# The first norm in two steps: scale rows first, weight chunk 0 multiplied without the shift, shift rows loaded behind two weight blocks

**Trace summary.** One profiled execution on the slowest core, in us unless ns is written; L12 is line 12 of the kernel. 1 busy time (PEld: TensorE's weight loads), 2 busy tenths in 40 slices (PEclk: granted clock), 3 DMA queues, 4 the chain that ended last, 5 costly groups with the idle time before them and its releaser, 6 DMA issues. The chain is left out here.

```text
span 2265.6 us, 23976 instructions
## 1 busy us (share of the span) xinstructions
PE 1974.7 (87%) x8056; PEld 1235.6 (55%) x8056; DVE 1562.4 (69%) x2947; ACT 1023.5 (45%) x2157; POOL 620.4 (27%) x559
## 2 busy tenths in 40 slices
PE   5999899777777888899989988788888879889998
PEld 4986666222222333379866634334333326878987
DVE  6977786766667676578877776667777755565654
ACT  4344355444444444445444554444454444544443
POOL 0000044533434444100003444444444430310000
PEclk9999999999999999999999999999999999999999
DMA  8886699999999999886669999999999995333553
GB/s 325 294 324 216 245 412 392 419 421 421 422 421 421 422 421 421 341 319 241 224 244 373 420 418 421 420 422 421 421 416 421 421 422 193 112 133 136 179 193 132
DMA packets 112396, 761.24 MB, mean 336 GB/s; under 512 B 12832, under 2 KB 13600, under 8 KB 26128
## 3 DMA queue, kind: packets, MB, share of 16 engines
q0 software_dynamic: 76480, 548.94, 58.4%
q1 hardware_dynamic: 34832, 207.74, 24.8%
q10 hardware_dynamic: 960, 3.01, 0.4%
HBM read 758.60 MB, written 1.05 MB: 335 GB/s over the span
## 5 line engine op out<-in xcount | busy, mean ns | idle before, releaser
L974 PE MATMUL pair<-uv,p_diag 128*128 128x512 f32 x1352 | 659.4, 622 | 160.8 <-ACT p_diag L2267 160.1
L1656 DVE CUSTOM_DVE_ANT_0 uv<-uv,p_h 128x1024 f32<-128x1024 f32 x338 | 413.7, 1225 | 252.7 <-DMA uv<-in_peer_uv,p_idx 251.4
L552 POOL DMA_INDIRECT uv<-in_peer_uv,p_idx x338 | 386.7, 1144 | 582.9 <-PE pair L974 434.1
L974 PEld LDWEIGHTS pair<-uv,p_diag 128*128 128x128 f32 x1352 | 242.4, 193 | 548.0 <-ACT p_diag L2267 330.3
L1242 DVE TENSOR_TENSOR ring_low<-ring,ring_high 128x2048 fp32r<-128x2048 f32 x144 | 328.8, 2297 | 116.4 <-ACT ring_high L2072 115.4
L2259 ACT ACTIVATE p_act<-p_dot 128x1 f32<-128x1 f32 x512 | 103.3, 202 | 620.5 <-DVE p_dot L1656 616.9
L2072 ACT ACTIVATE ring_high<-ring 128x2048 fp32r<-128x2048 f32 x144 | 271.6, 1908 | 182.2 <-DMA ring<-in_ret_w_in 51.3
L697 PE MATMUL pair<-hT_high,ring_high 128*128 128x256 f32 x960 | 286.5, 298 | 1.3 <-ACT b_cgT L2159 1.2
L697 PE MATMUL pair<-hT_low,ring_high 128*128 128x256 f32 x960 | 271.9, 283 | 0.0
L974 PE MATMUL pair<-uv_high,p_diag 128*128 128x512 f32 x464 | 224.5, 614 | 36.4 <-ACT p_diag L2267 36.2
L697 PE MATMUL pair<-hT_high,ring_low 128*128 128x256 f32 x896 | 253.9, 283 | 0.0
(11 more groups left out here) (399 smaller groups left out, 2733.0 us busy)
## 6 DMA issues: line engine op xcount, KB each, us to landing
ada<-in_ada_w SPq DMA_DIRECT2D x50, 512.0 KB, 6.0
ring<-in_ret_w_in SPq DMA_DIRECT2D x24, 1024.0 KB, 7.0
ring<-in_sgu_w_in SPq DMA_DIRECT2D x24, 1024.0 KB, 6.6
ring<-in_w_up SPq DMA_DIRECT2D x16, 1024.0 KB, 4.8
ring<-in_w_down SPq DMA_DIRECT2D x16, 1024.0 KB, 4.8
mod<-in_ada_w SPq DMA_DIRECT2D x30, 512.0 KB, 6.4
ring<-in_peer_w_query SPq DMA_DIRECT2D x12, 1024.0 KB, 7.9
ring<-in_sgu_w_out SPq DMA_DIRECT2D x12, 1024.0 KB, 5.8
```

The lines of the kernel that those rows point to most:

```text
L552: nc.gpsimd.indirect_dma_start(uv_rows[SLOT[l][s]].rearrange("p a d -> p (a d)"), None, experts, bass.IndirectOffsetOnAxis(ap=p_idx[:, k:k ...
L974: mm = nc.tensor.matmul(acc[:, half, :], p_diag[:, n % DIAGS, :], v[:, half * 512:(half + 1) * 512], start=(k == 0), stop=(k == PICKS - 1))
L1656: V.tensor_tensor_reduce(out=u, in0=u, in1=p_h[:, s // PICKS, :], scale=1.0, scalar=0.0, op0=ALU.mult, op1=ALU.add, accum_out=p_dot[:, n % ...
```

**Starting point.**

- median of 3 runs: 2269.21 us (2264.98 to 2269.32)
- the profiled execution: 2267.35 us, its span 2265.6 us, mean granted TensorE clock 0.983
- busy in the span: PE 1974.7 us (87%), DVE 1562.4 us (69%), ACT 1023.5 us (45%), POOL 620.4 us (27%)
- DMA: 761.24 MB, mean 336 GB/s; 419 GB/s in the stretch from 10 to 20 us
- waits of 28 to 80 us on TensorE: PE pair L716 for DVE hT_low L1252 3.6 us (1); PEld pair L716 for DVE ring_low L1242 3.7 us (1)

**Task.**

```python
c_act = jax.nn.silu(c)
for layer in range(DEPTH):
    mod = c_act @ ada_w[layer] + ada_b[layer]
    sh1, sc1, g1, sh2, sc2, g2 = jnp.split(mod, 6, axis=-1)
    h = modulate(rmsnorm(x, norm_mix[layer]), sh1, sc1)     # rmsnorm(x) * gain * (1 + sc1) + sh1
    ...
    y = retention_mixer(h, ...)                             # starts with proj = h @ w_in, w_in 1024 x 6144
    x = x + g1[:, None, :] * y
    h = modulate(rmsnorm(x, norm_ffn[layer]), sh2, sc2)
    x = x + g2[:, None, :] * peer_ffn(h, ...)
x = rmsnorm(x, norm_final)
# then second_block(x, ...): attention and convolution, memory attention, MLP
```

**Change tried.** The row blocks of `ada_w` are loaded as separate scale and shift rows (0.5 MB each): the scale rows with `x` first, then weight blocks 0 and 1, then the shift rows, then block 2. `first_cols` of the scale is made first; `hT` is made from it without the shift, and chunk 0 is multiplied by it. Then VectorE sums the first 512 columns of the shift rows (TensorE takes the other 512 by small matmuls), ScalarE makes all of `r_full` and `hT_high` a second time with the shift, VectorE `hT_low` again, and chunks 1 to 11 use that. TensorE multiplies the shift with chunk 0's weights (`shift_products`, 64 matmuls of two columns), and VectorE adds the result to chunk 0's sum before it is rotated (`add_first_shift`). ScalarE, not VectorE, now writes `r_full`. The load of the first later `ada` rows and of the decay table waits for the shift's sums.

```diff
@@ -159,7 +159,7 @@
         return [("hT", n, t, g) for t, g in (sorted(ALL, key=lambda p: p[1]) if n in BY_HALVES else ALL)]
     def mods(*vs):
         return [("mod", v, half) for v in vs for half in range(2)]
-    out = turned(0) + [("first_mod", v) for v in range(2)] + mods(2, 3, 4) + [("ret_s", h) for h in range(RET_HEADS)] + mods(5) + [("ygT", b) for b in range(8)] + mods(6)
+    out = turned(0) + [("first_mod", v) for v in range(2)] + [("first_shift",)] + mods(2, 3, 4) + [("ret_s", h) for h in range(RET_HEADS)] + mods(5) + [("ygT", b) for b in range(8)] + mods(6)
     for l in range(2):
         hT = turned(1 + 2 * l)
         out += hT
@@ -256,6 +256,8 @@
         hs = hp[0]
         col = sb("col", [P, 89])
         first_cols = sb("first_cols", [P, 2, KD])
+        shift_parts = sb("shift_parts", [P, KD, 2], F32R)
+        first_fix = sb("first_fix", [P, 4])
 
         def at(name, offset, *shape, dt=F32):
 
@@ -265,7 +267,8 @@
         hT_high, hT_low = at("hT_high", 0, KD, S, dt=F32R), at("hT_low", 2048, KD, S, dt=F32R)
         hT = (hT_high, hT_low)
 
-        first_rows = [at(f"first{k}", (8192 + 2048 * k) if k < 7 else 2048, 2, D) for k in range(KD)]
+        first_rows = [[at(f"first_scale{k}", (9216 + 2048 * k) if k < 7 else 3072, D) for k in range(KD)],
+                      [at(f"first_shift{k}", (8192 + 2048 * k) if k < 7 else 24576, D) for k in range(KD)]]
         ada_rows = {a: mod[:, a[1] // 3, a[1] % 3, :] if a[0] == "mod" else at(f"ada{a[1]}", a[1], D) for a in sorted(set(ADA_AT))}
         mod_gain, bias_row = gain[:, 0, :], gain[:, 1, :]
         r_xT, r_full = at("r_xT", 6144, KD, S), at("r_full", 4096, KD, S)
@@ -348,7 +351,8 @@
         final_rows, final_sq, final_ms, final_root = sem("final_rows"), sem("final_sq"), sem("final_ms"), sem("final_root")
         c_ready, ones_ready = sem("c_ready"), sem("ones_ready")
         x_ready, root_ready, h_ready = sem("x_ready"), sem("root_ready"), sem("h_ready")
-        first_in = [sem(f"first_in{k}") for k in range(KD)]
+        first_in = [[sem(f"first_in{v}_{k}") for k in range(KD)] for v in range(2)]
+        first_shift_ready, unshifted_used = sem("first_shift_ready"), sem("unshifted_used")
         first_used, rstd_ready, first_cols_ready, first_low = sem("first_used"), sem("rstd_ready"), sem("first_cols_ready"), sem("first_low")
         ada_in = {a: sem(f"ada_in_{a[0]}{a[1]}") for a in ada_rows}
         ada_used, bias_zero = sem("ada_used"), sem("bias_zero")
@@ -463,7 +467,7 @@
             if old is not None:
                 eng.wait_ge(ada_used, old + (1 if old % KD == KD - 1 else 2))
             if j == 0:
-                eng.wait_ge(first_used, KD + 1)
+                eng.wait_ge(small_ready, SMALL[("first_mod", 1)] + 1)
             if ADA_AT[j] == ("arena", 21504) and j // KD == 9:
                 eng.wait_ge(v_ready, TT)
             if ADA_AT[j] == ("arena", 17920) and old is None:
@@ -494,8 +498,12 @@
         @block.sync
         def _(sp):
             sp.dma_start(col[:], w["cols"]).then_inc(c_in, 16)
+            def load_first(v, k):
+
+                sp.dma_start(first_rows[v][k], w["ada_w"][0, k * P:(k + 1) * P, (1 - v) * D:(2 - v) * D]).then_inc(first_in[v][k], 16)
+
             for k in range(KD):
-                sp.dma_start(first_rows[k].rearrange("p a d -> p (a d)"), w["ada_w"][0, k * P:(k + 1) * P, 0:2 * D]).then_inc(first_in[k], 16)
+                load_first(0, k)
                 if k == 1:
                     sp.dma_start(x[:], w["x"][0].rearrange("(t p) d -> p t d", p=P)).then_inc(x_in, 16)
                     sp.dma_start(ident[:], w["ident"]).then_inc(cst_in, 16)
@@ -511,6 +519,9 @@
                 if i in behind_rows:
                     sp.wait_ge(dot_ready, behind_rows[i])
                 sp.dma_start(raws[raw_at[i]], blocks[i]).then_inc(w_in[raw_at[i]], 16)
+                if i == 1:
+                    for k in range(KD):
+                        load_first(1, k)
                 for j in loaded_after[i]:
                     if j == 6 * KD:
                         sp.wait_ge(x_ready, norm_count(2, 1))
@@ -700,23 +711,44 @@
                     if tiles[-1] == 3:
                         mm.then_inc(sum_ready if kb == kt // BK - 1 else w_used, 1)
 
-            def first_columns_product():
-
-                name = ("ret_in", 0)
+            def first_columns_product(c):
+
+                name = ("ret_in", c)
                 open_sum(name)
                 acc = sum_of(name)
                 for kb in range(2):
                     high, low = split(first_block_of[name] + kb)
                     for k in range(BK):
                         kk = kb * BK + k
-                        pe.wait_ge(first_low, kk + 1)
+                        pe.wait_ge(first_low, c * KD + kk + 1)
                         for nt in range(4):
                             n_tile = slice(nt * P, (nt + 1) * P)
                             for j, (a, b) in enumerate(((high, hT[0]), (high, hT[1]), (low, hT[0]))):
                                 mm = nc.tensor.matmul(acc[:, nt // 2, nt % 2 * S:(nt % 2 + 1) * S], a[:, k, n_tile], b[:, kk, :],
                                                       start=(kk == 0 and nt % 2 == 0 and j == 0), stop=(kk == KD - 1 and j == 2),
                                                       skip_group_check=True)
-                    mm.then_inc(sum_ready if kb else w_used, 1)
+                    if c:
+                        mm.then_inc(sum_ready if kb else w_used, 1)
+                    elif kb:
+                        mm.then_inc(unshifted_used, 1)
+
+            def shift_products():
+
+                name = ("first_shift",)
+                pe.wait_ge(first_shift_ready, 2)
+                open_small(name)
+                for kb in range(2):
+                    high, low = split(first_block_of[("ret_in", 0)] + kb)
+                    for nt in range(4):
+                        n_tile = slice(nt * P, (nt + 1) * P)
+                        for k in range(BK):
+                            kk = kb * BK + k
+                            for j, part in enumerate((high, low)):
+                                mm = nc.tensor.matmul(small_of(name)[:, 2 * nt:2 * nt + 2], part[:, k, n_tile], shift_parts[:, kk, :],
+                                                      start=(kk == 0 and nt == 0 and j == 0), stop=(kk == KD - 1 and j == 1), skip_group_check=True)
+                    mm.then_inc(small_ready if kb else w_used, 1)
+                pe.wait_ge(small_ready, SMALL[name] + 1)
+                pe.sem_inc(sum_ready, 1)
 
             def sum_mod(v):
 
@@ -730,12 +762,20 @@
 
             def sum_first_columns(v):
 
-                pe.wait_ge(first_used, KD + v)
+                pe.wait_ge(first_used, KD * (v + 1))
+                if v == 1:
+                    for k in range(KD):
+                        pe.wait_ge(first_in[1][k], 16)
                 name = ("first_mod", v)
                 open_small(name)
-                for f in range(KD):
-                    mm = nc.tensor.matmul(small_of(name)[:, f:f + 1], first_rows[KD - 1][:, 1 - v, f * P:(f + 1) * P], ones[:, 0:1],
+                for f in range(KD if v == 0 else KD // 2):
+                    mm = nc.tensor.matmul(small_of(name)[:, f:f + 1], first_rows[v][KD - 1][:, f * P:(f + 1) * P], ones[:, 0:1],
                                           start=True, stop=True)
+                if v == 1:
+                    for f in range(KD // 2, KD):
+                        for k in range(KD):
+                            mm = nc.tensor.matmul(small_of(name)[:, f:f + 1], first_rows[1][k][:, f * P:(f + 1) * P], col[:, k:k + 1],
+                                                  start=(k == 0), stop=(k == KD - 1))
                 mm.then_inc(small_ready, 1)
 
             def keep_running(name, count):
@@ -804,8 +844,12 @@
                         pe.wait_ge(*taken_small(("hT", n, t, g)))
 
             def retention():
-                first_columns_product()
-                for c in range(1, 4):
+                first_columns_product(0)
+                sum_first_columns(1)
+                keep_running(("first_shift",), 2)
+                shift_products()
+                first_columns_product(1)
+                for c in range(2, 4):
                     columns_product(("ret_in", c), ("ret_in",), c, hT)
                 for c in range(4, 12):
                     if c in SUM_BEFORE:
@@ -1216,7 +1260,6 @@
             turn_rows(0, r_h)
             keep_running(("first_mod", 0), 4)
             sum_first_columns(0)
-            sum_first_columns(1)
             retention()
             peer(0)
             sgu()
@@ -1395,41 +1438,72 @@
                 bias, row_gain = col[:, 65:81].rearrange("p (a k) -> p a k", k=KD), col[:, 81:89]
                 dve.wait_ge(c_ready, 1)
                 did(V.tensor_scalar(bias[:, 1, :], bias[:, 1, :], 1.0, None, ALU.add))
-                for k in range(KD):
```

(95 more changed lines are left out.)

**Outcome.** The kernel now needs 0.93% more time.

| | before | after |
|---|---|---|
| median | 2267.9 us (2264.98 to 2269.32, 4 runs) | 2287.1 us (2284.05 to 2289.28, 4 runs) |
| ratio to before | | 1.0093, 95% interval 1.008 to 1.0105 |
| profiled execution, span | 2267.35 us, 2265.6 us | 2289.14 us, 2287.3 us |
| mean granted TensorE clock | 0.983 | 0.973 |

The account below looks back on a forecast made before the run. TensorE was taken to bound the kernel, with no slack until 200 us; waiting for VectorE's later lows, it loses 10 to 11 us, plus perhaps 1 us for the clock: 2280 us, range 2271 to 2287, slower 0.81.

Parts of the forecast that it names:

- An earlier start of 8 us: Ahead of chunk 0: the first product starts at 30 us instead of 37.95, the norm's reciprocal coming about 6 us earlier.
- Small matmuls of the shift's sums, 4 to 8 us, end near 48: Behind chunk 0, TensorE's 36 small matmuls for the shift's sums add 4 to 8 us, ending near 48.
- Fill (wide products without use that keep TensorE busy) and the shift's products, 5 us, so that chunk 1 starts near 53: Between the shift's sums and chunk 1: both take about 5 us, so chunk 1 starts near 53, 2 us later than before.
- A clock that falls in a gap of TensorE, 1 us: In TensorE's forecast wait from about 64 to 72 us: the clock falls, adding perhaps 1 us.
- VectorE's order makes the loss: rotary tables at 58.8, block 4's lows at 72.4, TensorE waits 8 us: Behind the second hT: VectorE finishes block 4's lows near 72.4, before 61.8; TensorE stands from about 64 to 72.
- The other side: only TensorE's work counts, at the fast clock, 2268 us: With sums and second hT overlapping better, small matmuls at fast clock: the 8 us gained about pays, 2268 us.

**Why the prediction was wrong.**

The prediction had the direction right. It forecast 2280 us, about 11 us more than the 2269.2 us it started from, and a range of 2271 to 2287 us; measured were 2287.1 us and 19 us more. That the time lies so near the top of the range is luck, as the mechanism it came from, a wait for VectorE, didn't occur. The main cause of the loss: the shift's term became work of TensorE itself, 27.8 us between chunk 0 and chunk 1 (45.7 to 73.5 us), 22 us of it at half clock, against a start won by 6.5 us.

With 62 of the 64 products of the shift with chunk 0's weights left out, chunk 1 started 14.3 us earlier in the trace. The ratio to before went only from 1.0093 to 1.0078, within the noise, as VectorE then held chunk 2 back by 7.8 us. With the rotary tables made earlier on VectorE as well, the first multiplication by the decay table came 12.4 us earlier and the ratio was 1.0061. With all work kept, but the shift's sums on VectorE and TensorE's wait for them filled with wide products, it was 1.0051.

- **An earlier start of 8 us.** Right in kind, 6.5 us in size (31.49 for 37.95 us). The norm's reciprocal came 4.2 us earlier (16.53 for 20.74), not 6.
- **Small matmuls of the shift's sums, 4 to 8 us, end near 48.** Mis-sized: 10.3 us, end at 56.0. The row that priced them, 16 float32 matmuls in 3.63 us, was from a stretch at full clock (1.00 from 30 to 34 us), so 36 matmuls were 8.2 us by that row, and the lower bound of 4 and the end near 48 had no row under them. After 51 us each took twice as long: 20 records of these sums from 48 to 50 us, 10 from 54 to 56.
- **Fill (wide products without use that keep TensorE busy) and the shift's products, 5 us, so that chunk 1 starts near 53.** This is the step that failed most: the two took 17.5 us, 12.5 of the 20.5 us by which chunk 1 came later than forecast (73.5 us). No row stood under the 5 us. The products are 64 matmuls with a new 128x128 stationary operand each. Each took 0.213 us, the spacing of the products of 256 columns in chunk 1 at the same clock, and 0.111 us at full clock, in the run with the sums on VectorE and the wait filled, whose clock held until 56.6 us. Even at full clock the 64 would be 7.1 us. That the load of the stationary operand sets this spacing is inferred from its being the same for 2 and 256 columns; no run varied the load.
- **A clock that falls in a gap of TensorE, 1 us.** Wrong in cause and size. It fell at 51 us while TensorE ran one small matmul after another, and stayed low through 22 us in which no gap was over 0.4 us. By an estimate from the distances at the two levels, the clock made some 12 of the 24 us by which the first multiplication by the decay table came later: 64 x (0.213 - 0.111) = 6.5 us in the products, about 2.7 in the sums (two records for each of the 36 matmuls, at 0.106 us 7.6 in all), 1.1 in the fill and 2.1 in chunk 1. No run held the clock at full through the whole stretch, so this share isn't measured. The kernel before has a fall that can't be told apart from a gap: at 35 us, 1 us into a wait of 3.6 us that stands right behind 3.6 us of the same small matmuls (stretches, TensorE alone).

```profile
34.00:35.00 1.00, 0.34 (x4) 1.00 1.05 442
35.00:36.00 1.00, 0.00 (x0) 0.66 0.95 393
36.00:37.00 1.00, 0.00 (x0) 0.50 1.12 467
```

- **VectorE's order makes the loss: rotary tables at 58.8, block 4's lows at 72.4, TensorE waits 8 us.** It didn't happen. TensorE's work pushed all of it back: VectorE waited 9.9 us for the shift's columns, the tables began at 66.7, and block 4 was ready at 81.6, 5.6 us before TensorE came. With the tables made earlier and nothing else changed, the kernel took 2290.6 us, ratio 1.0107, no faster. The chain was rightly read as a bound, but the second one: it showed as a wait of 7.8 us as soon as the products were out. The forecast loss of 10 to 11 us was also read 1 us too high: before, TensorE came to block 4 at 63.0, 1.2 us after it was ready, so 72.4 would be 9.4 us later.
- **The other side: only TensorE's work counts, at the fast clock, 2268 us.** TensorE's work did count alone, but it isn't paid by the earlier start even at that clock: 7.6 us of sums, 1.7 of fill and 7.1 of products, less 6.5, leave about 10 us (an estimate from the spacings above).

The Trainium skill, "TensorE: Matmul & The Clock Gate", section "LDWEIGHTS (loading the stationary operand)", gives the load as the number of columns divided by 1.2 in ns; an estimate from that page is 107 ns for 128 columns and 6.8 us for 64 loads. The traces, from start to start of the products, agree at full clock with 0.111 us and differ at half clock, where 0.213 us was measured. The same page, section "HAM oscillation — how this bites in real kernels", names idle gaps as what throttles the clock. The trace agrees where TensorE waited 7.8 us with the products left out: the clock fell in that wait. At 51 us in the changed kernel it fell without a gap, and there the measurement decides.

Not followed further: the first multiplication by the decay table comes 24.3 us later, the profiled span is 21.7 us longer and the medians differ by 19.2 us. Executions of one kernel differ by up to 9 us here (2295.7 to 2304.8 with wide products put between the small ones), so single microseconds of the later stages can't be laid to anything.

**What to carry to other kernels.**

Algebra that splits a sum so that the product can start early can move work to the engine that bounds the kernel. Price that work by the number of its matmuls, from a row, and at the clock of its own stretch, since a product of two columns cost as much here as one of 256. Where a waiting engine (here VectorE, 9.9 us) can take the reduction, let it, and fill TensorE's wait with wide products: that was the best of the variants that keep all the work, and it was still 0.5% slower than the kernel before. When two chains run side by side, write down the end of each; taking the first away wins only up to the second.

**What the runs showed of the hardware that was not expected.**

- A product of an fp32r stationary operand of 128x128 with two columns takes 0.213 us at granted clock 0.50 and 0.111 us at 1.00 from start to start, against 0.213 and 0.12 us with 256 columns.
- The granted clock can fall while TensorE is busy with one-column and two-column products: at 51 us in the changed kernel, 5 us after the last wide product, and at 56.6 us in the run with the sums on VectorE, fill in the wait and more fill up to 51 us.
- In the changed kernel it stayed at 0.50 through the fill and all 64 products of two columns, and came back in chunk 1 at 78.3 us, 4.8 us after chunk 1 began; in the run with the sums on VectorE and the wait filled it came back 3 us into chunk 1. In two other runs it came back about 1 us into the products, right behind the fill: at 51.8 us with the sums on VectorE and no fill in the wait, and at 64.4 us with wide products between the small ones.
